# Router work two tiles behind the output projection, expert rows weighted when they leave PSUM, and the second expert row added by an accumulating gather

## The edit

Four things change. In `mixer_out` the tiles are taken in another order, the 32-row tile first; transposes and router products of a tile come two tiles behind its own product instead of one step behind; GpSimd writes `h2` ungrouped and the transposes (here and in `experts`) read every eighth column instead; the last tile's `h2` is made by VectorE. In `route` a second chain of 18 products lists each slot's weight. In `experts` the copies of the result out of PSUM multiply by that weight. In `combine` all nine tiles have buffers of their own; each tile's first expert row is gathered two tiles ahead and its second is added to it by an accumulating gather (the first tile's is added by VectorE); GpSimd's multiply by `g2` and ScalarE's weighting are gone, VectorE multiplies by `g2`, and takes up the next tile's residual before it normalizes a tile. The lines that go are in the listing above; the diff shows mostly those that come.

```diff
+        ORDER = [PT] + list(range(PT))
+        LAG = 2
+        by_k = "p (q k) -> p k q"
...
+                    if n >= 2:
+                        pe.wait_ge(m_read[b], n // 2)
...
-                def transpose_h2(t):
...
+                def transpose_h2(n):
+                    rows, b = TILE_ROWS[ORDER[n]], n % 2
+                    pe.wait_ge(h2_done[b], n // 2 + 1)
                     for half in range(2):
-                        pe.wait_ge(h2T_copied[half], t)
+                        pe.wait_ge(h2T_copied[half], n)
                         for i in range(4):
                             k = 4 * half + i
                             last = nc.tensor.transpose(ps[:, 4 + half, i * P:i * P + rows],
-                                                       h_t[b][0:rows, k * P:(k + 1) * P], g.ident[0:rows, 0:rows])
+                                                       h_t[b][0:rows, :].rearrange(by_k, k=KD)[:, k, :],
+                                                       g.ident[0:rows, 0:rows])
                         last.then_inc(h2T_full[half], 1)
 
...
                 pe.wait_ge(w_in[0], 16)
-                product(0, 0)
-                pe.wait_ge(w_in[1], 16)
-                product(0, 1)
-                product(1, 0)
-                pe.wait_ge(wr_in, 32)
-                for t in range(NT):
-                    if t + 1 < NT:
-                        product(t + 1, 1)
-                    transpose_h2(t)
-                    if t + 2 < NT:
-                        product(t + 2, 0)
-                    route(t)
-                    if t:
-                        add_quarters(t - 1)
+                for n in range(NT):
+                    product(n, 0)
+                    if n >= LAG:
+                        if n == LAG:
+                            pe.wait_ge(wr_in, 32)
+                        transpose_h2(n - LAG)
+                    if n == 0:
+                        pe.wait_ge(w_in[1], 16)
+                    product(n, 1)
+                    if n >= LAG:
+                        route(n - LAG)
+                    if n > LAG:
+                        add_quarters(n - LAG - 1)
+                for n in range(NT - LAG, NT):
+                    transpose_h2(n)
+                    route(n)
+                    add_quarters(n - 1)
                 add_quarters(NT - 1)
 
             @block.scalar
...
+                def routed(n):
+                    rows = TILE_ROWS[ORDER[n]]
+                    for half in range(2):
+                        act.wait_ge(h2T_full[half], n + 1)
+                        act.wait_ge(part_full, n)
+                        nc.scalar.copy(hT_t[:, 4 * half:4 * half + 4, 0:rows],
+                                       ps[:, 4 + half, :].rearrange("p (k n) -> p k n", k=4)[:, :, 0:rows])\
+                            .then_inc(h2T_copied[half], 1)
+                    act.wait_ge(part_full, n + 1)
+                    act.wait_ge(logits_full, n)
+                    nc.scalar.copy(part[:, 0:rows], ps[:, 6, 0:rows]).then_inc(part_copied, 1)
+                for n in range(NT):
+                    if n >= LAG:
+                        routed(n - LAG)
+                    norm.deviation(nc, act, n, TILE_ROWS[ORDER[n]])
+                for n in range(NT - LAG, NT):
+                    routed(n)
 
...
                     norm.variance(nc, link, r, rows)
-                    if t >= 2:
-                        logits(t - 2)
-                    norm.apply(nc, dve, link, t, g.x1[0:rows, t, :], r, rows).then_inc(x1_done[b], 1)
-                logits(NT - 2)
-                logits(NT - 1)
+                    if n > LAG:
+                        logits(n - LAG - 1)
+                    norm.apply(nc, dve, link, n, g.x1[0:rows, t, :], r, rows).then_inc(x1_done[b], 1)
+                dve.wait_ge(x1_done[b], n // 2 + 1)
+                dve.wait_ge(h2_out[b], 16 * (n // 2))
+                for half in range(2):
+                    dve.wait_ge(h2T_full[half], n - 1)
+                link(nc.vector.tensor_tensor(r[:], g.x1[:, t, :], mod("sc2", t), ALU.mult))
+                nc.vector.tensor_tensor(h_t[b][:], r[:], mod("sh2", t), ALU.add).then_inc(h2_done[b], 1)
+                for n in range(NT - LAG - 1, NT):
+                    logits(n)
 
             @block.gpsimd
             def _(pool):
...
+                for n in range(NT - 1):
+                    t = ORDER[n]
+                    rows, b = TILE_ROWS[t], n % 2
+                    pool.wait_ge(h2_out[b], 16 * (n // 2))
...
                     link(nc.gpsimd.tensor_tensor(h_mid[0:rows, :], g.x1[0:rows, t, :], mod("sc2", t)[0:rows, :], ALU.mult))
-                    by_k = "p (q k) -> p k q"
-                    nc.gpsimd.tensor_tensor(h_t[b][0:rows, :].rearrange("p (k q) -> p k q", k=KD),
-                                            h_mid[0:rows, :].rearrange(by_k, k=KD),
-                                            mod("sh2", t)[0:rows, :].rearrange(by_k, k=KD), ALU.add)\
+                    nc.gpsimd.tensor_tensor(h_t[b][0:rows, :], h_mid[0:rows, :], mod("sh2", t)[0:rows, :], ALU.add)\
                         .then_inc(h2_done[b], 1)
...
+        weight_in_tile = sb("weight_in_tile", [P, 2 * NT, SLOT_TILES])
                 last.then_inc(listed, 1)
+                pe.wait_ge(weights_placed, 2)
+                for n in range(2 * NT):
+                    last = nc.tensor.matmul(ps[:, 3, 0:SLOT_TILES], at_row[:, n, :].bitcast(F32), weight_in_tile[:, n, :],
+                                            start=(n == 0), stop=(n == 2 * NT - 1))
+                last.then_inc(weights_listed, 1)
 
...
                 link(v.reciprocal(p_top[:], p_top[:]))
+                link(v.tensor_tensor(p_top[:], p_top[:], valid[:].unsqueeze(2), ALU.mult))
...
                     if i == 0:
                         link(last)
                 last.then_inc(placed, 1)
+                for i in range(2):
+                    at = slice(i * NT, (i + 1) * NT)
+                    v.tensor_tensor(weight_in_tile[:, at, :], in_tile[:, at, :],
+                                    g.weight[:, i, :].unsqueeze(2).to_broadcast([P, NT, SLOT_TILES]), ALU.mult)\
+                        .then_inc(weights_placed, 1)
                 dve.wait_ge(listed, 1)
                 v.tensor_copy(g.slot_list[:], ps[:, 2, 0:SLOT_TILES])
+                dve.wait_ge(weights_listed, 1)
+                v.tensor_copy(g.slot_weight[:], ps[:, 3, 0:SLOT_TILES])
...
                         for k in range(4):
                             last = nc.tensor.transpose(ps[:, half, k * P:(k + 1) * P],
-                                                       x[s][:, (4 * half + k) * P:(4 * half + k + 1) * P], g.ident[:])
+                                                       x[s].rearrange("p (q k) -> p k q", k=KD)[:, 4 * half + k, :],
+                                                       g.ident[:])
                         last.then_inc(xT_full[half][s], 1)
...
+            def weigh_dve(out, in_, weight):
+                return nc.vector.tensor_scalar(out, in_, weight, None, ALU.mult)
+            def weigh_act(out, in_, weight):
+                return nc.scalar.activation(out, in_, ACT.Copy, scale=weight)
+            def copy_y(eng, weigh, half, it, r):
                 use, s = pair_use(it, r)
                 eng.wait_ge(y_full[s], START + use + 1)
 
                 eng.wait_ge(stored[s], START + 16 * use)
-                copy(y[s][:, half * 512:(half + 1) * 512], ps[:, 6 + half, :]).then_inc(y_copied[half][s], 1)
+                weigh(y[s][:, half * 512:(half + 1) * 512], ps[:, 6 + half, :], g.slot_weight[:, bass.ds(W * it + r, 1)])\
+                    .then_inc(y_copied[half][s], 1)
...
+        y, y_other = m.sb("y", [P, NT, D]), m.sb("y_other", [P, D])
...
             def _(pool):
+                def gather(dst, choice, t, landed, **how):
+                    rows = TILE_ROWS[t]
+                    pool.indirect_dma_start(dst, None, g.y_rows, bass.IndirectOffsetOnAxis(g.slot[0:rows, choice, t:t + 1], 0),
+                                            **how).then_inc(landed, 16)
+                AHEAD = 3
+                gather(y[:, 0, :], 0, 0, first_in[0])
+                gather(y_other[:], 1, 0, both_in[0])
                 nc.gpsimd.memset(eps[:], EPS).then_inc(eps_set, 1)
+                for t in range(1, AHEAD):
+                    gather(y[0:TILE_ROWS[t], t, :], 0, t, first_in[t])
+                for t in range(1, NT):
+                    if t + AHEAD - 1 < NT:
+                        ahead = t + AHEAD - 1
+                        gather(y[0:TILE_ROWS[ahead], ahead, :], 0, ahead, first_in[ahead])
+                    pool.wait_ge(first_in[t], 16)
+                    gather(y[0:TILE_ROWS[t], t, :], 1, t, both_in[t], compute_op=ALU.add)
...
             @block.scalar
             def _(act):
+                    rows, at = TILE_ROWS[t], slice(t, t + 1)
+                    act.wait_ge(have_mean, t + 1)
```

(120 more changed lines are left out.)

69 lines of the change are left out of this document (14 added, 55 removed).

## The program it belongs to

```python
x = _layernorm(ALPHA * x + (1.0 + g1) * m, ln1_g, ln1_b)      # m = (gated mix) @ w_o
h2 = x * (1.0 + sc2) + sh2
f = _moe(h2, w_gr, b_gr, w_er, b_er, w_eg, w_eu, w_ed)
x = _layernorm(ALPHA * x + (1.0 + g2) * f, ln2_g, ln2_b)

def _moe(t, ...):                    # 4 groups of 4 experts, D_EXPERT = 256
    pg = softmax(t @ w_gr + b_gr); gi = argmax(pg); pg_top = pg[gi]
    el = (t @ w_er + b_er)[group gi]
    tw, ti = top_k(softmax(el), 2)
    tw = tw / sum(tw) * pg_top
    comb = the two weights of each row, at its two experts
    a = silu(t @ w_eg) * (t @ w_eu) * comb
    return a @ w_ed                  # summed over the experts
```

## Where the time went without the edit

| | us |
|---|---|
| median of 3 runs | 2039.28 (2037.49 to 2039.83) |
| the profiled execution, its own time | 2041.98 |
| the profiled execution, its span | 2040.2 |

### Its profile

One profiled execution on the slowest core, in us unless ns is written; L12 is line 12 of the kernel. 1 busy time (PEld: TensorE's weight loads), 2 busy tenths in 40 slices (PEclk: granted clock), 3 DMA queues, 4 the chain that ended last, 5 costly groups with the idle time before them and its releaser, 6 DMA issues. The chain is left out here.

```text
span 2040.2 us, 30485 instructions
## 1 busy us (share of the span) xinstructions
PE 1695.2 (83%) x11079; PEld 1061.2 (52%) x11079; DVE 736.1 (36%) x1167; ACT 430.6 (21%) x755; POOL 298.7 (15%) x392
## 2 busy tenths in 40 slices
PE   5999999689886988888859999979951999999920
PEld 3444445544443665565549999954431444444400
DVE  2011117355443434334344545424343111111138
ACT  1000003143343222222123333310000111111122
POOL 0000002100001211111021313103340110110034
PEclk8999999767787899999969999989975999999965
DMA  7433420000001999999925454552115899999644
GB/s 305 134 103 107 147 87 24 1 1 0 0 0 53 331 386 387 387 387 387 343 62 135 122 149 119 134 197 73 42 44 203 319 372 362 371 364 367 255 151 146
DMA packets 218794, 385.49 MB, mean 189 GB/s; under 512 B 18221, under 2 KB 110014, under 8 KB 210519
## 3 DMA queue, kind: packets, MB, share of 16 engines
q1 hardware_dynamic: 205560, 336.85, 47.2%
q0 software_dynamic: 8560, 30.97, 4.2%
q10 hardware_dynamic: 4608, 16.78, 2.0%
HBM read 354.48 MB, written 30.07 MB: 188 GB/s over the span
## 5 line engine op out<-in xcount | busy, mean ns | idle before, releaser
L326 PE MATMUL ps<-w_w,g_arena 128*128 128x512 f32 x512 | 228.6, 605 | 8.0 <-issue 4.3
L2121 PE MATMUL ps<-we_w_gu,g_arena 128*128 128x512 f32 x512 | 226.7, 596 | 1.7 <-ACT g_arena L2170 1.0
L1503 PE MATMUL ps<-mix_x_hi,mix_w_hi 128*128 128x352 f32 x576 | 188.8, 328 | 19.4 <-DVE mix_x_lo L1467 17.0
L1503 PE MATMUL ps<-mix_x_hi,mix_w_lo 128*128 128x352 f32 x576 | 187.8, 326 | 0.0
L1503 PE MATMUL ps<-mix_x_lo,mix_w_hi 128*128 128x352 f32 x576 | 187.3, 325 | 0.0
L326 PEld LDWEIGHTS ps<-w_w,g_arena 128*128 128x128 f32 x512 | 97.8, 194 | 127.7 <-issue 126.3
L1133 PE MATMUL ps<-g_ident,sat_k_pg 128*128 128x128 f32 x1024 | 128.7, 280 | 41.6 <-DMA sat_k_pg<-cache_k 37.7
L2121 PEld LDWEIGHTS ps<-we_w_gu,g_arena 128*128 128x128 f32 x512 | 97.8, 191 | 124.7 <-issue 123.6
L1133 PEld LDWEIGHTS ps<-g_ident,sat_k_pg 128*128 128x128 f32 x1024 | 113.6, 143 | 74.4 <-issue 68.9
L1545 DVE TENSOR_TENSOR mix_w_lo<-mix_w_raw,mix_w_hi 128x1024 fp32r<-128x1024 f32 x73 | 125.8, 1754 | 33.2 <-ACT mix_w_hi L1530 25.1
L1678 PE MATMUL ps<-mo_w_o,m_mT 128*128 128x512 f32 x256 | 119.1, 623 | 11.5 <-DMA mo_w_o<-w_o 11.5
(11 more groups left out here) (371 smaller groups left out, 2122.3 us busy)
## 6 DMA issues: line engine op xcount, KB each, us to landing
sat_k_pg<-cache_k SPq DMA_DIRECT2D x256, 256.0 KB, 8.3
sat_v_pg<-cache_v SPq DMA_DIRECT2D x256, 256.0 KB, 8.3
we_w_gu<-w_exp_gate SPq DMA_DIRECT2D x32, 1024.0 KB, 10.2
we_w_gu<-w_exp_up SPq DMA_DIRECT2D x32, 1024.0 KB, 12.2
we_w_dn<-w_exp_down SPq DMA_DIRECT2D x32, 1024.0 KB, 8.9
mix_w_raw<-w_in SPq DMA_DIRECT2D x49, 512.0 KB
g_arena<-w_ada SPq DMA_DIRECT2D x16, 1024.0 KB
y_rows<-g_arena ACTq DMA_DIRECT2D x32, 512.0 KB, 9.3
```

The lines of the kernel that those rows point to most:

```text
L326: last = nc.tensor.matmul(ps[:, b, :], g.hT[:, k, t * P:(t + 1) * P], w[s][:, k, :], start=(k == 0), stop=(k == KD - 1))
L1503: last = nc.tensor.matmul(out, w[p][:, at], v[:, x, :], start=(i == 0 and k == 0), stop=(i == len(w_chunks) - 1 and k == 2))
L2121: last = nc.tensor.matmul(ps[:, 2 + s, :], xT[s][:, k, :], w_gu[w][:, :, k * DE:(k + 1) * DE], start=(k == 0), stop=(k == KD - 1))
```

## Forecast, written ahead of the run

The prediction took TensorE to bound the expert loop, and latency chains the two stages before and after it. Output projection, routing and last stage summed to 23 - 6 + 15 = 32 us faster: 2007 us, range 1994 to 2025.

## On the chip

New time over old: 0.9832, so faster.

The kernel after took 2004.57 us (median of 4 runs, 2001.99 to 2006.64), against 2038.79 us for the kernel before in the same comparison: ratio 0.9832, 95% interval 0.9815 to 0.9849, or 34.2 us less. The profiled execution took 2005.72 us, with a span of 2003.8.

The account below looks back on a forecast made before the run.

Parts of the forecast that it names:

- The waits of the loop go: Output projection: two products between h2 and its transposes make about 13 us of TensorE's waits in the loop vanish.
- the clock: Output projection loop: TensorE's granted clock of 0.91 beside idle gaps rises towards 1, worth perhaps 5 us.
- The tail: Output projection after the last product: 25 us becomes one full tile's chain without GpSimd, 17 us in all.
- The start: Output projection: the short tile first needs both halves of the weights early, 3 us lost.
- Routing: End of routing: an added plain f32 product chain takes about 8 us, mostly delaying the experts' first gathers, 6 us lost.
- The expert loop: Experts: stays as it is; strided transposes cost no more, and weighted evictions replace copies off the path.
- The last stage: Combine: a tile's chain falls from 7.36 to 5.3 us, less 2 to 3 for late gathers; about 15 us saved.
- The accumulating gathers as the strongest risk: Combine: at 14 us a tile they set the pace, losing 53 us instead of winning 15; about 2075 us.

## Looking back

### Why the time fell by 34 us, and where the prediction's reasons held

The prediction said 2007 us, 32 us faster; 2004.57 us was measured, 34.2 less. The main cause is a wait of VectorE in the output projection that it did not name: ending this wait alone makes the kernel before 19.9 us faster. The second is the last stage, for the reasons that it gave. By stages, the output projection gained 24.1 us (said: 23), routing up to the first transpose of the experts lost 4.7 (said: 6), the expert loop lost 1.7 (said: nothing), and the last stage gained 16.6 (said: 15).

**The waits of the loop go (said: 13 us, plus 5 for the clock).** The gain is there: six waits ahead of transposes, 13.1 us together, are gone. The reason given for it was wrong. The prediction put this idle time of TensorE down to the distance between a product and its transposes, which the change raises from two half products to three. In the kernel before, VectorE read the logits of a tile two behind between a tile's statistics and its normalization. Its instructions run in order, and those logits came out of TensorE's queue only behind the next half product. In a typical tile VectorE stood 7.9 us on that read, 37.0 us in all from 1380 to 1520 us of the trace, and GpSimd and then TensorE waited on what came late. Moving the two lines of that read behind the normalization, and nothing else, took the kernel before from 2039.7 to 2019.8 us, which is 19.9 of the 34.2 us, and 21.5 of the 24.1 us that the output projection gained. From the first product to the last TensorE then took 134.1 us, against 149.5 before and 135.1 after the whole change, and a tile of the loop took 15.6 us in both, so the greater distance and the new order of tiles brought nothing on top there. The change has no such wait in its loop, since its logits are of three tiles behind and are there when VectorE comes to them (5.2 us of waits, all behind the last product). That the forecast was near in spite of the wrong reason is luck: by either reason the same waits vanish. The Trainium skill, page "PSUM — Partial Sum Buffer", section "Engine vs sequencer instructions", says that the queues of ScalarE, VectorE and GpSimd are strictly first in, first out; this trace agrees: from 1485.0 us VectorE stood idle for 7.88 us ahead of the logits, while the normalization behind them needed only a statistic done at 1485.0 and a square root done at 1485.4.

The clock was worth more than the 5 us said. From tile to tile the loop took 19.45 us before and 15.62 after, 3.83 less, while the wait itself was 2.35. The other 1.5 us a tile, some 7 us over five tiles, are products and transposes at a lower clock: on the mean of four tiles 0.94 of 2.4 GHz was granted before and 1.00 after, and in three of these four tiles before, the half product behind the wait took 8.5 to 8.7 us instead of 7.03. With the transposes of the kernel after moved to one tile behind, the stall was 4.5 us a tile and the tile 6.6 us longer, and with 11 us more of waiting at the start and 6 us more at the last tile the whole took 2065.4 us. A stall on TensorE cost 1.6 times itself in the one case and 1.5 times in the other.

**The tail (said: 25 us to 17).** From the last product to the last logits it took 25.1 us before and 15.5 after. With the logits read moved alone it was 19.1, so 6 of the 9.6 us are again the in-order wait; the remainder is the change's, and it is not shown by a run what the short tile first and what the last `h2` on VectorE gives of it.

**The start (said: 3 us lost).** With the 32-row tile first, TensorE waited 1.8 us for the second half of the weights and 2.8 us ahead of the first transposes, and the half product behind that wait took 10.17 us against 7.03: about 7.7 us together. The loop's larger gain from the clock covers this. From the first product to the last the time fell by 14.5 us, where 13 and 5 less 3, so 15, was said; two terms that missed in opposite directions made this sum come out.

**Routing (said: 8 us of work, 6 lost).** The second chain of 18 f32 products takes 7.9 us, and the first transpose of the experts comes 4.7 us later behind the logits. The difference was hidden: in the kernel before, SyncE issues the first expert weights for 12.4 us and ends last in the stage, 4 us behind the slot list, and the stage cannot end before it. With the chain in float32r, one record per product and 4.0 us, the kernel took 1999.5 us and the first transpose came as early as in the kernel before.

**The expert loop (said: unchanged).** Its length went from 371.9 to 373.5 us. Of this 1.2 us lie between the first transposes and the second, where the first products took 9.89 us against 8.66, at a granted clock of 0.76 against 0.85. The prediction took the strided reads for free from transposes in another stage, at the low clock. At full clock they are not quite: a transpose's weight load went from 141 to 189 ns at the median. The matrix part of a transpose stayed at 273 and 274 ns, and eight of them at 1.04 us, so that nothing of it shows in time. The weighted evictions took 751 ns on VectorE and 687 on ScalarE against 692 and 586 for the copies, on engines that wait for TensorE anyway.

**The last stage (said: 5.3 us a tile, 15 us saved).** This held: 5.31 to 5.32 us a tile, 7.36 before, and 16.6 us less. Seven tiles gained 14.3 of it and the short last one 3.1 (2.7 us instead of 5.8), while the first tile's final pass came 0.9 us later behind the first gather, where 2 to 3 us were set aside for late gathers. Single parts were worth this, each undone in the kernel after: the order that hides ScalarE 12.4 us of the stage, the accumulating gathers 5.2 us (one pass of 1.22 us on eight tiles, less one wait of 5.0), the `g2` multiplication away from GpSimd 11.6 us. They don't add up to the gain, since each undone part exposes another limit: with the multiplication back on GpSimd, GpSimd's two gather issues and one multiplication, about 6.7 us a tile, set the pace. The slow pass of the kernel before, 2.82 us where the same instruction takes 1.27 with GpSimd idle (the last tile's of 32 rows, in the same trace) and 1.28 for 128 rows in the kernel after, fits what the Trainium skill says on the page "GPSIMD Engine Reference", section "Specifications": GpSimd shares its interfaces to SBUF with VectorE, and contends with instructions of VectorE that have two SBUF inputs. With the multiplication back on GpSimd, the two normalizing passes took 1.27 or 1.28 us in eight of nine tiles, where they hardly met a multiplication, and 4.39 and 3.24 us in the one where they ran beside two of them.

**The accumulating gathers as the strongest risk (said: at 14 us a tile they could set the pace).** They did not. From issue to landing they and the first gathers took 8.9 us at the median in the middle of the stage, and VectorE waited once, 5.0 us, for the second tile.

### What to carry to other kernels

Before giving an engine's wait to the distance between producer and consumer, follow the producer's own timeline: an idle stretch between two of its instructions that don't depend on each other is an in-order wait, and moving one cheap read behind the urgent work may get most of what a deeper pipeline gets. Count a stall inside a TensorE loop at more than its length, for the clock it costs: here 2.35 us a tile cost 3.83, and 4.5 us cost 6.6. And when work is taken off an engine or given to it, count the gather issues on it too.

### What was not expected of the hardware

- Transposes that read their stationary operand with a step of 32 bytes load it in 189 ns instead of 141 at the full clock, and in 226 against 231 at the low one; behind a matrix part of 273 ns neither shows. A step is not the only thing that goes with this length: the loads ahead of the 512-column products, which have no step, took 190 ns in both kernels.
- A stall of 4.5 us ahead of the transposes left the next eight transposes at 1.97 us and the half product behind them at 8.95, against 1.05 and 7.03: 2.8 us lost to the clock in this tile, 2.1 us a tile on the mean.
- In the kernel after, with VectorE idle, a plain gather's issue on GpSimd took 0.94 to 1.00 us and an accumulating one 1.55; beside VectorE's passes the plain ones took 1.6 to 2.0 us. In the kernel before, one of the two issues of a tile took 1.8 us and the other 0.97 with VectorE as busy, so what lengthens an issue is not shown.
